# DeltaNet chain order: three one-product inversion items in a row, projection pieces in front of them

## The chip, the cores and the metric

The kernel runs on one core of one Trainium2 chip. The metric is the device time of one execution in microseconds (us). The kernel before took 3042.96 us, the median of three runs (3038.2 to 3044.3).

## The reference, cut to what matters

The model is a backbone of two layers over 128 context tokens and 256 latent tokens (384 in all, D = 2048, everything in f32). Layer 0 is attention, layer 1 a bidirectional gated DeltaNet with 16 key heads and 32 value heads. The change touches layer 1 alone. There each chunk of tokens needs the inverse of a unit lower triangular matrix:

```python
a_mat = (jnp.where(strict, jnp.einsum('bhnid,bhnjd->bhnij', kb, k) * decay, 0.0)
         + jnp.eye(DN_CHUNK, dtype=jnp.float32))
rhs = jnp.concatenate([v * beta[..., None], kb * jnp.exp(gc)[..., None]], axis=-1)
sol = lax.linalg.triangular_solve(a_mat, rhs, left_side=True, lower=True, unit_diagonal=True)
```

Besides, layer 1 has a large projection, `proj = h @ w_in`, with 2048 rows and 12416 columns of weights, a convolution of width 5 over the tokens (`short_conv`), the scan over the chunks, and an output projection.

## The kernel before

**Staging.** The kernel is a row of phases, each written once for every engine: modulation vectors, attention with its projection, the output projection, and then layer 1. Layer 1 has `dnP` (one turn: the projection of the first head), `dn0` (a loop of 8 turns), half of the output projection (`outA`), `dn1` (a loop of 7 turns) and `dnE` (one turn: the last head's chain). A turn of `dn0` and `dn1` does two things at once: the projection of the next head, which needs nothing of this turn, and the chain of this head, which is a long row of small dependent products. In `dnP` there is no chain, in `dnE` no projection.

**Projection pieces.** Weights come as halves of 128 x 1024 f32 through four slots. A head has 12 halves, numbered 0 to 11 (k). For a better precision, ScalarE copies each half into `w_hi` (`split_hi`, L405), and VectorE makes `w_lo` = raw - `w_hi` (`split_lo`, L413). TensorE multiplies a half in 8 pieces (FILL = 8); a piece is three matmuls of 128 x 384 (L445, L446, L447). I write 7.0 for piece 0 of half 7. With the first piece of half k, ScalarE and VectorE have in their order the split of half k + 3, which ScalarE may begin when TensorE has finished half k - 1. Tied to further pieces there are the copies of a finished tile into `padded` (L945, L946), the five taps of the convolution on VectorE (the first is L1262, the others L1264; a tap stands at pieces 0, 2, 4, 6 and then 0 again), and the SiLU of the result on ScalarE (L951).

**The chain's inversion.** A turn has three chunks (c = 0, 1, 2) of 128 tokens, and for each of them four matrices of 128 x 128 (two directions, two value heads). The stages are in `INVERT`: ct, then p2/p2t, p4/p4t/x1, p8t/x2, x3, xt0, and three Newton steps of t and then xn/xt; at the end res and xf. An item `("invert", stage, c)` does one stage of one chunk. Its products are four matmuls or transposes of 128 x 128 each (L766 and L774), that go to one of four PSUM banks used in a ring. A product's bank is free when the product four before it has been read. After t, VectorE computes d = 2 - t (L1347, tile `inv_d`), and xn and xt of the same chunk need that d. After xn and xt, ScalarE copies to SBUF (L934), and the next t of that chunk needs the copies.

**What sets the order.** `_chain` is a list of (weight, item). `merge` puts the 96 pieces of the projection among the items in proportion to the weights: an item of weight w has about w pieces ahead of it. Every engine walks through the resulting list `DN_PLAN` in its order, and each engine works strictly in the order in which its instructions are written. Here the stages with one product are x3, xt0, t1, t2, t3, res and xf (seven of them), and in the plan before they read piece, item 0, piece, item 1, piece, item 2.

Of the kernel before, what the change touches and what calls it, by code (L numbers as in the profile page):

```python
# [37 lines left out]
CHUNKS = T // P  # L38
# [111 lines left out]
INVERT = [["ct"], ["p2", "p2t"], ["p4", "p4t", "x1"], ["p8t", "x2"], ["x3"], ["xt0"]]  # L150
for _n in range(1, NEWTON + 1):
# [6 lines left out]
_chain = [(5, ("norms",)), (2.5, ("decay", 0)), (2, ("decay", 1)), (1.5, ("broad", 1)), (0, ("unit",)), (2, ("decay", 2)),  # L158
          (1.5, ("broad", 2)), (1, ("gram", 0)), (2, ("gram", 1)), (2, ("gram", 2)), (1, ("values", 0)),
          (1, ("values", 1))]  # L160
for _stage in range(len(INVERT) - 1):
    _chain += [(3 if _stage < 2 and c < 2 - _stage else 2 if _stage < 2 else 1, ("invert", _stage, c)) for c in range(CHUNKS)]
_chain += [(1, ("recall", "A"))] + [(1, ("invert", len(INVERT) - 1, c)) for c in range(CHUNKS)]
_chain += [(4, ("apply", "0")), (0, ("apply", "A")), (3, ("state", "A")), (0, ("state", "0")), (3, ("recall", "B")),
           (3, ("apply", "B")), (3, ("out",)), (0, ("squares",)), (2, ("out_norm",))]

# [1441 lines left out]
```

How the kernel before makes its waits and increments, by code:

```python
        def raw_wait(eng, phase, turn, k):  # L383
            n, _, per, _, _, _ = pos[phase]
            eng.wait_ge(raw_full[(n + k) % RAW_SLOTS], 16 * ((n + k) // RAW_SLOTS + 1) + turn * (16 * per // RAW_SLOTS))
            return (n + k) % RAW_SLOTS
# [10 lines left out]
        def split_hi(act, phase, turn, k):  # L398
            raw_n, mk = split_place(phase, turn, k)
            _, _, per, split, _, _ = pos[phase]
            act.wait_ge(raw_full[raw_n % RAW_SLOTS], 16 * (raw_n // RAW_SLOTS + 1) + turn * (16 * per // RAW_SLOTS))
            if mk >= SPLIT_SLOTS:
                act.wait_ge(s["halves_done"], mk - SPLIT_SLOTS + 1 + turn * split)
            nc.scalar.activation(w_hi[:, mk % SPLIT_SLOTS, :], raw[:, raw_n % RAW_SLOTS, :], ACT.Copy)\
                .then_inc(s["hi_ready"], 1)
# [1 line left out]
        def split_lo(dve, phase, turn, k):  # L408
            raw_n, mk = split_place(phase, turn, k)
            split = pos[phase][3]
            dve.wait_ge(s["hi_ready"], mk + 1 + turn * split)
            nc.vector.tensor_tensor(w_lo[:, mk % SPLIT_SLOTS, :], raw[:, raw_n % RAW_SLOTS, :],
                                    w_hi[:, mk % SPLIT_SLOTS, :].bitcast(F32), ALU.subtract)\
                .then_inc(consumed[raw_n % RAW_SLOTS], 1)
# [1 line left out]
        def operands_ready(pe, phase, k, part):  # L417
# [6 lines left out]
            name = f"lo{kt}" if chunk == 1 else f"y_lo{kt}"  # L424
            if known is not None:
                pe.wait_ge(steps.sems["dve"], steps.base("dve", made) + known.order[made, "dve"].index(name) + 1)
```

## Time and profile before

| | us | busy share |
|---|---|---|
| median of the runs | 3042.96 | |
| span of the profiled execution | 3035.0 | |
| TensorE (PE) | 2776.8 | 91% |
| TensorE's weight loads (PEld) | 2680.1 | 88% |
| VectorE (DVE) | 1887.6 | 62% |
| ScalarE (ACT) | 1375.1 | 45% |
| GpSimd (POOL) | 577.0 | 19% |

The page gives the span of the profiled execution, 3035.0 us, which is 8 us less than the median of the runs. The loop `dn0` starts at 1085.0 us and `dn1` at 2061.6 us, and a turn takes 102.4 us. In the timeline of an engine each row has the start, the length, the instruction, its output and inputs, and in brackets how long the engine was idle before it and who ended that. The end of a matmul is modelled, and matmuls overlap, so distances are taken from start to start.

### The profile page before, as it was taken

What the parts mean: (1) busy time and instruction counts of PE and PEld (TensorE: products, weight loads), DVE (VectorE), ACT (ScalarE), POOL (GpSimd) and SP (SyncE); (2) the same over time, 40 slices, a digit from 0 to 9 for tenths busy, and PEclk for the clock granted to TensorE, in tenths of its full rate; (3) what the DMA queues carried; (4) which work ended last, traced back from release to release, by engine and by line L of the source; (5) the groups of instructions that cost most, each with busy time, mean ns of one, the idle gap of its engine ahead of it and who ended that gap; (6) DMA issues with size and microseconds to landing.
All of it is one profiled execution on the core that took longest, in us unless ns stands there. A gap on an engine that the chain in (4) does not pass through costs nothing. (4 is left out here: it accounts for less than half of the span.)

```text
span 3035.0 us, 51975 instructions
## 1 busy us (share of the span) xinstructions
PE 2776.8 (91%) x17133; PEld 2680.1 (88%) x17133; DVE 1887.6 (62%) x3054; ACT 1375.1 (45%) x2263; POOL 577.0 (19%) x716
## 2 busy tenths in 40 slices
PE   2459999999998799999999999898999999998797
PEld 2458999999998789999999999898999999997797
DVE  3888888888843555666566656435556655665333
ACT  1033344334333545565556555324555655555422
POOL 3312222222111121122112211102211221122011
PEclk9999999999999799999999999999999999999799
DMA  8556666666643222112112222333211221121042
GB/s 239 189 198 223 232 229 229 227 233 231 220 146 117 104 81 70 65 66 69 63 65 68 69 67 66 132 124 111 74 58 66 69 69 62 62 73 45 4 165 91
DMA packets 115499, 362.09 MB, mean 119 GB/s; under 512 B 29056, under 2 KB 31232, under 8 KB 114560
## 3 DMA queue, kind: packets, MB, share of 16 engines
q1 hardware_dynamic: 69408, 252.74, 24.4%
q0 software_dynamic: 21200, 87.04, 8.6%
q10 hardware_dynamic: 24848, 21.76, 2.6%
q8 instruction: 24, 0.39, 0.1%
q14 instruction: 19, 0.16, 0.0%
HBM read 345.76 MB, written 15.73 MB: 119 GB/s over the span
## 5 line engine op out<-in xcount | busy, mean ns | idle before, releaser
L445 PE MATMUL bank<-h_hi,w_hi 128*128 128x384 f32 x2576 | 964.4, 374 | 49.0 <-DVE h_lo L1106 34.3
L447 PE MATMUL bank<-h_hi,w_lo 128*128 128x384 f32 x2576 | 872.8, 339 | 0.0
L446 PE MATMUL bank<-h_lo,w_hi 128*128 128x384 f32 x2576 | 870.1, 338 | 0.0
L413 DVE TENSOR_TENSOR w_lo<-raw,w_hi 128x1024 fp32r<-128x1024 f32 x418 | 542.3, 1299 | 436.1 <-ACT w_hi L405 399.6
L405 ACT ACTIVATE w_hi<-raw 128x1024 fp32r<-128x1024 f32 x418 | 442.1, 1060 | 457.2 <-PE bank L447 428.9
L445 PEld LDWEIGHTS bank<-h_hi,w_hi 128*128 128x128 f32 x2576 | 491.6, 191 | 72.2 <-issue 45.4
L446 PEld LDWEIGHTS bank<-h_lo,w_hi 128*128 128x128 f32 x2576 | 492.5, 191 | 13.5 <-issue 7.2
L447 PEld LDWEIGHTS bank<-h_hi,w_lo 128*128 128x128 f32 x2576 | 488.3, 190 | 0.0
L1071 DVE SCALAR_TENSOR_TENSOR ada_terms<-raw_ada,cond_rows 128x1024 f32<-128x1024 f32 x256 | 312.7, 1221 | 11.2 <-DMA raw_ada<-in_late 6.7
L445 PE MATMUL bank<-y_hi,w_hi 128*128 128x384 f32 x768 | 262.8, 342 | 29.2 <-DVE y_lo L1176 22.0
L446 PE MATMUL bank<-y_lo,w_hi 128*128 128x384 f32 x768 | 261.8, 341 | 0.0
L447 PE MATMUL bank<-y_hi,w_lo 128*128 128x384 f32 x768 | 261.7, 341 | 0.0
L1462 POOL TENSOR_TENSOR qk_sq<-conv 128x386 f32<-128x386 f32 x34 | 27.6, 831 | 942.4 <-PE bank L716 908.6
L571 PE MATMUL bank<-cond,raw 128*128 128x2 f32 x384 | 84.8, 354 | 107.1 <-DMA raw<-in_stream 56.5
L571 PEld LDWEIGHTS bank<-cond,raw 128*128 128x128 f32 x384 | 83.3, 331 | 108.5 <-DMA raw<-in_stream 57.9
L1264 DVE SCALAR_TENSOR_TENSOR conv<-padded,conv_w,conv 128x386 f32<-128x386 f32 x256 | 169.2, 661 | 13.1 <-DVE conv L1264 9.0
L445 PEld LDWEIGHTS bank<-y_hi,w_hi 128*128 128x128 f32 x768 | 147.6, 192 | 31.4 <-issue 23.2
L934 ACT ACTIVATE inv_g<-bank 128x512 fp32r<-128x512 f32 x240 | 143.2, 597 | 46.8 <-PE bank L774 41.5
L1071 DVE SCALAR_TENSOR_TENSOR ada_terms<-raw,cond_rows 128x1024 f32<-128x1024 f32 x80 | 125.3, 1567 | 53.3 <-ACT cond L831 32.5
L1347 DVE SCALAR_TENSOR_TENSOR inv_d<-bank,twice 128x512 fp32r<-128x512 f32 x144 | 96.0, 686 | 100.2 <-PE bank L766 100.2
L1410 POOL DMA_DIRECT2D raw_ada<-in_late x128 | 68.8, 538 | 448.8 <-DVE ada_terms L1071 357.6
L446 PEld LDWEIGHTS bank<-y_lo,w_hi 128*128 128x128 f32 x768 | 147.5, 192 | 0.0
(216 smaller groups left out, 4410.7 us busy)
## 6 DMA issues: line engine op xcount, KB each, us to landing
raw<-in_stream SPq DMA_DIRECT2D x482, 512.0 KB, 3.3
raw_ada<-in_late POOLq DMA_DIRECT2D x128, 512.0 KB, 3.7
x_kept<-y POOLq DMA_DIRECT2D x2, 3072.0 KB, 9.8
y<-x_kept POOLq DMA_DIRECT2D x2, 3072.0 KB, 10.2
bias<-in_rpb ACTq DMA_DIRECT2D x16, 256.0 KB, 6.2
S<-in_state ACTq DMA_DIRECT2D x16, 256.0 KB, 2.6
out_state_out<-s_out ACTq DMA_DIRECT2D x16, 256.0 KB, 2.1
y<-in_x ACTq DMA_DIRECT2D x1, 3072.0 KB, 21.0
```

The costliest lines, as they stand in the source:

```text
L405: nc.scalar.activation(w_hi[:, mk % SPLIT_SLOTS, :], raw[:, raw_n % RAW_SLOTS, :], ACT.Copy)\
L413: nc.vector.tensor_tensor(w_lo[:, mk % SPLIT_SLOTS, :], raw[:, raw_n % RAW_SLOTS, :], w_hi[:, mk % SPLIT_SLOTS, :].bitcast(F32), ALU.subtr ...
L445: nc.tensor.matmul(bank[:, 0:T], w_hi[:, slot, w], hi[:, kt, :], start=kt == 0, stop=False)
L446: nc.tensor.matmul(bank[:, 0:T], w_hi[:, slot, w], lo[:, kt, :], start=False, stop=False)
L447: last = nc.tensor.matmul(bank[:, 0:T], w_lo[:, slot, w], hi[:, kt, :], start=False, stop=kt == KT - 1)
L571: mm = nc.tensor.matmul(bank[:, 2 * tile:2 * tile + 2], weights[:, j * P:(j + 1) * P], cond[:, kt, :], start=kt == 0, stop=kt == KT - 1)
L934: done("act", name, nc.scalar.activation(dst, src, ACT.Copy))
L1071: i = nc.vector.scalar_tensor_tensor(ada_terms[:], weights, 1.0, cond_rows[:, g, half * HALF:(half + 1) * HALF], ALU.mult, ALU.mult, accum ...
L1264: i = nc.vector.scalar_tensor_tensor(dst, src, w, dst, ALU.mult, ALU.add)
L1347: done("dve", f"{name}_{c}", nc.vector.scalar_tensor_tensor(inv["d", c][:], src, -1.0, ident if name == "res" else two, ALU.mult, ALU.add))
L1410: pool.dma_start(raw_ada[:, k % 2, :], dram["late"][bass.ds(8 * turn + k, 1)].rearrange("a p f -> p (a f)"))\
L1462: done("pool", f"square{n}", nc.gpsimd.tensor_tensor(qk_sq[:, n, :], conv[:, n, :], conv[:, n, :], ALU.mult))
```

## The change

The list `_chain` is made with other weights. In a stage with one product per chunk, from x3 on, the three items have the weights 3, 0, 0 where they had 1, 1, 1. The same is done with the last stage, xf. The sum of the weights stays at 91.5, and no instruction is added or taken away.

```diff
--- before.py
+++ after.py
@@ -159,8 +159,12 @@
           (1.5, ("broad", 2)), (1, ("gram", 0)), (2, ("gram", 1)), (2, ("gram", 2)), (1, ("values", 0)),
           (1, ("values", 1))]
 for _stage in range(len(INVERT) - 1):
-    _chain += [(3 if _stage < 2 and c < 2 - _stage else 2 if _stage < 2 else 1, ("invert", _stage, c)) for c in range(CHUNKS)]
-_chain += [(1, ("recall", "A"))] + [(1, ("invert", len(INVERT) - 1, c)) for c in range(CHUNKS)]
+    if len(INVERT[_stage]) == 1 and _stage >= 2:
+
+        _chain += [((CHUNKS, 0, 0)[c], ("invert", _stage, c)) for c in range(CHUNKS)]
+    else:
+        _chain += [(3 if _stage < 2 and c < 2 - _stage else 2 if _stage < 2 else 1, ("invert", _stage, c)) for c in range(CHUNKS)]
+_chain += [(1, ("recall", "A"))] + [((CHUNKS, 0, 0)[c], ("invert", len(INVERT) - 1, c)) for c in range(CHUNKS)]
 _chain += [(4, ("apply", "0")), (0, ("apply", "A")), (3, ("state", "A")), (0, ("state", "0")), (3, ("recall", "B")),
            (3, ("apply", "B")), (3, ("out",)), (0, ("squares",)), (2, ("out_norm",))]
```

In the plan the seven stages now read piece, piece, piece, item 0, item 1, item 2. All else stands where it stood: the stages with two and three products, and all that comes before x3 and behind xf. For t2 and t3 `merge` gives:

```
before  [xn1_2/xt1_2] 6.7 [t2_0] 7.0 7.1 [t2_1] 7.2 [t2_2] 7.3 [xn2_0/xt2_0]
after   [xn1_2/xt1_2] 6.7 7.0 7.1 7.2 [t2_0] [t2_1] [t2_2] 7.3 [xn2_0/xt2_0]
before  [xn2_2/xt2_2] 7.6 [t3_0] 7.7 [t3_1] 8.0 [t3_2] 8.1 [xn3_0/xt3_0]
after   [xn2_2/xt2_2] 7.6 7.7 8.0 [t3_0] [t3_1] [t3_2] 8.1 [xn3_0/xt3_0]
```

**TensorE at t3, in a turn of `dn0`.** A row of three with 128x384 is a piece, and `inv_x0,inv_mtr0` is t3 of chunk 0. Before:

```order
L766 MATMUL bank2<-inv_x0_73,inv_mtr0_95 128x128 x4
L445 MATMUL bank0<-h_hi,w_hi 128x384
L446 MATMUL bank0<-h_lo,w_hi 128x384
L447 MATMUL bank0<-h_hi,w_lo 128x384
L513 REGISTER_ALU
L766 MATMUL bank3<-inv_x1_78,inv_mtr1_98 128x128 x4
L438 REGISTER_ALU
L445 MATMUL bank1<-h_hi,w_hi 128x384
L446 MATMUL bank1<-h_lo,w_hi 128x384
L447 MATMUL bank1<-h_hi,w_lo 128x384
L513 REGISTER_ALU
L766 MATMUL bank4<-inv_x2_83,inv_mtr2_101 128x128 x4
```

After (the lines stand four further down in the file):

```order
L442 REGISTER_ALU
L449 MATMUL bank1<-h_hi,w_hi 128x384
L450 MATMUL bank1<-h_lo,w_hi 128x384
L451 MATMUL bank1<-h_hi,w_lo 128x384
L517 REGISTER_ALU
L770 MATMUL bank2<-inv_x0_73,inv_mtr0_95 128x128 x4
L517 REGISTER_ALU
L770 MATMUL bank3<-inv_x1_78,inv_mtr1_98 128x128 x4
L517 REGISTER_ALU
L770 MATMUL bank4<-inv_x2_83,inv_mtr2_101 128x128 x4
```

Piece 8.0 (the one with `bank1`) stood between t3_1 and t3_2, and now stands ahead of all three; 7.7 moved in the same way.

**VectorE at t2.** `inv_d0<-bank5,twice` is d of t2 for chunk 0, `w_lo` the split of half 10 that goes with piece 7.0, and L1264 (L1268) the last tap of a convolution, also of piece 7.0. Before:

```order
L1347 SCALAR_TENSOR_TENSOR inv_d0_69<-bank5,twice 128x512
L412 REGISTER_ALU
L413 TENSOR_TENSOR w_lo<-raw,w_hi 128x1024
L513 REGISTER_ALU
L1264 ISA
L1264 SCALAR_TENSOR_TENSOR conv_115<-padded_105,conv_w,conv_115 128x386
L513 REGISTER_ALU
L1347 SCALAR_TENSOR_TENSOR inv_d1_74<-bank2,twice 128x512
L513 REGISTER_ALU
L1347 SCALAR_TENSOR_TENSOR inv_d2_79<-bank3,twice 128x512
```

After:

```order
L416 REGISTER_ALU
L417 TENSOR_TENSOR w_lo<-raw,w_hi 128x1024
L517 REGISTER_ALU
L1268 ISA
L1268 SCALAR_TENSOR_TENSOR conv_115<-padded_105,conv_w,conv_115 128x386
L517 REGISTER_ALU
L1351 SCALAR_TENSOR_TENSOR inv_d0_69<-bank5,twice 128x512
L517 REGISTER_ALU
L1351 SCALAR_TENSOR_TENSOR inv_d1_74<-bank2,twice 128x512
L517 REGISTER_ALU
L1351 SCALAR_TENSOR_TENSOR inv_d2_79<-bank3,twice 128x512
```

The split and the tap stood behind d of chunk 0, and now stand ahead of it.

**VectorE at t3.** The split is that of half 11, with piece 8.0, and L1262 (L1266) is the first tap of the next tile. Before:

```order
L1347 SCALAR_TENSOR_TENSOR inv_d0_69<-bank2,twice 128x512
L513 REGISTER_ALU
L1347 SCALAR_TENSOR_TENSOR inv_d1_74<-bank3,twice 128x512
L412 REGISTER_ALU
L413 TENSOR_TENSOR w_lo<-raw,w_hi 128x1024
L460 REGISTER_ALU
L513 REGISTER_ALU
L1262 ISA
L1262 TENSOR_SCALAR conv_115<-padded_105,conv_w 128x386
L513 REGISTER_ALU
L1347 SCALAR_TENSOR_TENSOR inv_d2_79<-bank4,twice 128x512
```

After:

```order
L416 REGISTER_ALU
L417 TENSOR_TENSOR w_lo<-raw,w_hi 128x1024
L464 REGISTER_ALU
L517 REGISTER_ALU
L1266 ISA
L1266 TENSOR_SCALAR conv_115<-padded_105,conv_w 128x386
L517 REGISTER_ALU
L1351 SCALAR_TENSOR_TENSOR inv_d0_69<-bank2,twice 128x512
L517 REGISTER_ALU
L1351 SCALAR_TENSOR_TENSOR inv_d1_74<-bank3,twice 128x512
L517 REGISTER_ALU
L1351 SCALAR_TENSOR_TENSOR inv_d2_79<-bank4,twice 128x512
```

The split and the tap stood behind d of chunks 0 and 1, and now stand ahead of all three.

## Rows read from the trace of the kernel before

**Rows 1.** The page's first line: span and instructions.
```profile
span 3035.0 us, 51975 instructions
```

**Rows 2.** TensorE groups by line: count | busy us, mean ns | idle before.
```profile
L766 PE MATMUL bank<-inv_d,inv_g 128*128 128x128 f32 x768 | 107.2, 262 | 0.0
```

**Rows 3.** Windows: length, busy us (count) per engine, clock, DMA share, GB/s.
```profile
1494.90:1597.40 102.50, 100.99 (x678) 96.44 (x677) 62.96 (x108) 58.42 (x105) 21.34 (x25) 1.00 0.20 66
2779.00:2870.00 91.00, 74.49 (x400) 66.83 (x398) 35.46 (x75) 42.81 (x81) 15.76 (x18) 0.76 0.03 8
```

**Rows 4.** Timeline, TensorE, turn from 1494.9, second step: start us, us, instruction.
```profile
1552.42 0.61 PE L766 MATMUL bank<-inv_g,inv_d 128*128 128x128 f32 x4
1552.87 0.39 PE L445 MATMUL bank<-h_hi,w_hi 128*128 128x384 f32 x1
...
1553.45 0.56 PE L766 MATMUL bank<-inv_x,inv_mtr 128*128 128x128 f32 x4
1553.84 0.39 PE L445 MATMUL bank<-h_hi,w_hi 128*128 128x384 f32 x1
```

**Rows 5.** Timeline, ScalarE, same turn: splits begun with halves 7 and 8.
```profile
1554.04 1.06 ACT L405 ACTIVATE w_hi<-raw 128x1024 fp32r<-128x1024 f32 x1
...
1562.32 1.06 ACT L405 ACTIVATE w_hi<-raw 128x1024 fp32r<-128x1024 f32 x1 [0.46 <-PE bank L447]
```

**Rows 6.** Timeline, VectorE, same turn, second and third step.
```profile
1554.04 0.69 DVE L1347 SCALAR_TENSOR_TENSOR inv_d<-bank,twice 128x512 fp32r<-128x512 f32 x1 [2.21 <-PE bank L766]
1555.13 1.23 DVE L413 TENSOR_TENSOR w_lo<-raw,w_hi 128x1024 fp32r<-128x1024 f32 x1 [0.40 <-ACT w_hi L405]
1556.28 0.62 DVE L1264 SCALAR_TENSOR_TENSOR conv<-padded,conv_w,conv 128x386 f32<-128x386 f32 x1
1556.81 1.28 DVE L1347 SCALAR_TENSOR_TENSOR inv_d<-bank,twice 128x512 fp32r<-128x512 f32 x2
...
1563.41 1.23 DVE L413 TENSOR_TENSOR w_lo<-raw,w_hi 128x1024 fp32r<-128x1024 f32 x1
...
1564.88 0.69 DVE L1347 SCALAR_TENSOR_TENSOR inv_d<-bank,twice 128x512 fp32r<-128x512 f32 x1
```

**Rows 7.** Timeline, TensorE, same turn, end of half 7.
```profile
1561.94 0.34 PE L447 MATMUL bank<-h_hi,w_lo 128*128 128x384 f32 x1
1562.12 0.56 PE L766 MATMUL bank<-inv_x,inv_mtr 128*128 128x128 f32 x4
```

**Rows 8.** Timeline, TensorE, same turn: two pieces in a row.
```profile
1513.05 0.33 PE L445 MATMUL bank<-h_hi,w_hi 128*128 128x384 f32 x1
...
1513.57 0.33 PE L445 MATMUL bank<-h_hi,w_hi 128*128 128x384 f32 x1
```

**Rows 9.** Timeline, VectorE, same turn: the result TensorE waits for.
```profile
1526.79 0.67 DVE L1339 TENSOR_TENSOR inv_mt<-bank,consts 128x512 f32<-128x512 f32 x1
```

**Rows 10.** Timeline, TensorE, same turn: the waiting product, and what follows.
```profile
1527.51 0.66 PE L766 MATMUL bank<-inv_e,inv_d 128*128 128x128 f32 x4 [0.22 <-DVE inv_mt L1339]
1528.01 0.39 PE L445 MATMUL bank<-h_hi,w_hi 128*128 128x384 f32 x1
```

**Rows 11.** Timeline, TensorE, same turn: res products with a piece between.
```profile
1568.32 1.05 PE L766 MATMUL bank<-inv_x,inv_mt 128*128 128x128 f32 x8
1569.13 0.42 PE L445 MATMUL bank<-h_hi,w_hi 128*128 128x384 f32 x1
...
1569.74 1.05 PE L766 MATMUL bank<-inv_x,inv_mt 128*128 128x128 f32 x8
```

**Rows 12.** Timeline, TensorE, last chain, without pieces: res, then recall A.
```profile
2841.67 2.94 PE L766 MATMUL bank<-inv_x,inv_mt 128*128 128x128 f32 x24
2844.44 1.03 PE L704 MATMUL bank<-S,dn_qk 128*128 128x256 f32 x4
```

**Rows 13.** Timeline, TensorE, same turn: third stage, three products in a row.
```profile
1532.79 0.61 PE L766 MATMUL bank<-inv_g,inv_f 128*128 128x128 f32 x4
1533.23 0.61 PE L766 MATMUL bank<-inv_x,inv_g 128*128 128x128 f32 x4
```

## The prediction

> **What bounds the kernel now.** I read the page's first line, then TensorE's groups, then a table by stretches, and last the timelines of one turn. The profiled span is 3035.0 us [rows 1]. In one turn of the loop with chain and projection, 102.5 us long, TensorE is busy for 100.99 us at a granted clock of 1.00, VectorE for 62.96 and ScalarE for 58.42 [rows 3]. So TensorE sets the pace there, and all the others have slack; the question is only whether TensorE's own row of work gets longer or shorter, and whether it begins to wait. The Newton products xn are free of waits now: the group `inv_d,inv_g`, which holds them, stands 0.0 us idle over 768 matmuls [rows 2]. The 15 turns of `dn0` and `dn1` are touched, so 1 us in a turn is 15 us in all. `dnP` and `dnE` keep their order.
>
> **First part: TensorE's own row.** Nothing is added; the neighbours change. A product of four matmuls ahead of a piece takes 0.39 us (1553.45 to 1553.84), one behind another product 0.45 (1552.42 to 1552.87), and a piece behind a product 0.58 (1552.87 to 1553.45) [rows 4]. Of a row of three, the middle one takes 0.44 [rows 13]. A piece behind a piece takes 0.52 [rows 8]. A stage took 3 x (0.58 + 0.39) = 2.91 us; it becomes 0.58 + 2 x 0.52 + 0.39 + 2 x 0.45 = 2.91. What the pieces gain by standing together, the products lose by it. That holds for x3, t1, t2, t3 and xf, and I take it for the transposes of xt0 too, which no row shows in such a row at this clock. For res (f32, twice as long) it was 0.81 + 0.61 a pair [rows 11], 4.26 in all. The last chain shows three of them in a row in 2.77 [rows 12]; with the pieces that is 2.77 + 0.58 + 1.04 = 4.39, so +0.13. If they are as even as the others it is 0. I take +0.07, a little over 1 us in 15 turns; the ends are 0 and 2 us.
>
> What the Trainium skill says of this speaks for another price. Its page "TensorE: Matmul & The Clock Gate", section "Back-to-back issue gap", gives about 81 ns for each matmul of 128 columns in a steady stream with its weight loads. A row of products would then take 0.32 us for each, not 0.45, and each of the fourteen products that now follow another would be 0.12 us cheaper than in my sum. The trace doesn't agree: the row of three in the third stage runs at 110 ns a matmul [rows 13]. The measurement decides.
>
> **Second part: the distances.** What an item of chunk 2 waits for, and what waits for it, stays as far away as it was. Items of chunks 0 and 1 move back by two pieces and one. In front of them that is more time for what they need. Behind them it is less: t of chunk 0 stood three pieces ahead of xn of chunk 0, and now has one piece and the other two products. From xf and res the next readers stay far, and `apply 0` waits for chunk 2 in any case. So the three places t1, t2, t3 decide. There VectorE must make d of chunk 0 between the start of t_0 and the start of xn_0, which are now 0.39 + 2 x 0.45 + 0.57 = 1.86 us apart. VectorE begins 0.59 us after t_0 (1553.45 [rows 4], 1554.04 [rows 6]) and takes 0.69 [rows 6]. TensorE starts 0.05 after such an end: 1526.79 + 0.67 = 1527.46 [rows 9], and the product at 1527.51 [rows 10]. That makes 1.33, with 0.53 to spare, if VectorE is free. It works strictly in its written order, so what matters is what stands ahead.
>
> At **t1** there stand the split with 6.0 and two taps. Counted as for t3 below, split and first tap are done 2.76 us after piece 6.0 starts; the second tap takes 0.53 (1556.28 to 1556.81 [rows 6]), so VectorE is free by 3.3, or 3.5 with a short wait between the taps. TensorE starts t1_0 after 6.0, the three transposes (about 1.2), 0.6 and two pieces, 3.4 us after 6.0; VectorE is wanted at 4.0. No stall.
>
> At **t2** the split and the tap with piece 7.0 come ahead of d of chunk 0; they stood behind it. ScalarE begins this split at 1554.04, right behind its copies of xt1 [rows 5], whose product started at 1552.42 [rows 4]; the change leaves that as it is. VectorE follows at 1555.13 (split), 1556.28 (tap), 1556.81 (then d of chunk 1, now of chunk 0) [rows 6]. So d is ready at 1556.81 + 0.69 + 0.05 = 1557.55. TensorE gets to xn2_0 at 1552.87 + 0.58 (6.7) + 3 x 0.53 (7.0 to 7.2) + 1.29 (the row) + 0.57 (7.3) = 1556.90. It stalls for 0.65 us.
>
> At **t3** it is the same with piece 8.0, and worse: at t2 two pieces stand between the one with the split and the row, here none does. Let 8.0 start at time 0. The last matmul of 7.7 starts 0.18 earlier (1561.94 to 1562.12 [rows 7]), and ScalarE begins the split 0.38 after that matmul's start (1562.32 [rows 5]), so at 0.20. VectorE follows 1.09 later (1563.41), and is done with split and first tap 1.47 after that (1564.88) [rows 6]: it starts d of chunk 0 at 2.76, and TensorE may go at 2.76 + 0.74 = 3.50. TensorE is there at 0.53 + 1.29 + 0.57 = 2.39. It stalls for 1.11 us. Behind both stalls d of chunks 1 and 2 comes in time: they follow on VectorE at steps of 0.6 us, and xn_1 comes 1.5 us behind xn_0.
>
> A product that had to wait is slower itself: 0.50 us from its start to the next (1527.51 to 1528.01 [rows 10]) against 0.39 or 0.45. Twice 0.11 is 0.22 us. Between 0 and 0.22 is open, since that wait was for a bank and this one is for an operand; I take 0.22, from the nearest row.
>
> By the Trainium skill, the same page, section "Architectural detail: the array is 16× 32×32, not 1× 128×128", TensorE's queue holds 64 instructions and can pull weight loads ahead of running matmuls. The weights of xn are there early, only its moving operand is late, so this rule would hide the loads behind the wait. The sum would be about 3 us smaller. No row here shows such a case.
>
> What else is queued behind the waiting product is TensorE's whole row, and everybody follows TensorE, so nobody else gets late. Nothing gives the time back: the waits that are left in a turn (in the second stage, and at the end) lie ahead of and behind these places and hang on TensorE's own earlier products.
>
> **Sum.** A turn: 0.65 + 1.11 + 0.22 + 0.07 = 2.05 us. Times 15 it is 30.8 us. The span becomes 3035.0 + 30.8 = 3065.8, and with the 8.0 us between span and median the time is 3073.8 us, 1.0% more.
>
> **The rivals.**
> A. *One stall only, or smaller ones.* If VectorE is done sooner than the old order shows, because ScalarE or the taps have less ahead of them, or if the later one of the two stalls falls away, 0.65 to 1.2 us a turn are left: 3053 to 3062 us. Against it: every link from ScalarE's split on is taken from rows as it will be.
> B. *The row of products is cheap, and it isn't slower.* The place is the fourteen products that now follow another. If each took 0.32 us and not 0.45, a turn would give back 14 x 0.12 = 1.7 us of the 2.05, and the time would be 3048 us, within 0.2%. The point from which it decides is 0.30 us for a product. That is the rule of the page named above. Against it: 0.44 and 0.45 [rows 4, 13].
> C. *The stalls are hidden after all, no change.* That would need d to come 1.1 us earlier on VectorE. 3041 to 3046 us. Only a change that doesn't do what the two orders show would give that.
> D. *The clock.* If TensorE's pauses made the chip grant less: the stretch of the last chain, in which TensorE is busy for 74.49 of 91.00 us, has 0.76 [rows 3]; the turn has 1.00 with pauses of 1.5 us in all [rows 3], one of them 0.22 [rows 10], and would have 3.3 us of them. If each turn came down to 0.98, it would take 2 us more, and the time would be about 3104 us. A third stall at t1 is of this side too: it needs VectorE 0.5 us later than worked out, and gives 3080 to 3085.
>
> **How the numbers follow.** The forecast has 0.80, A 0.08, B 0.03, C 0.04, D with the third stall 0.05. Within the forecast, 3070 to 3078 is what the open terms allow (the waiting products 0 to 3.3 us less, res 1 us either way, a run's own spread of 3 us). The range takes in most of A above and the third stall: 3060 to 3082 us. A measurement of this kernel can tell about 0.2% (6 us) from no change. Slower: forecast, A and D, 0.92. Same: B and C in the main, 0.06. Faster: 0.02, for a row of products that is even cheaper than B.
>
> **What would show it.** In the profile after, the group `inv_d,inv_g` should have idle time ahead of it, released by VectorE's `inv_d`: some 0.5 us at t2 and 0.95 at t3 by the modelled ends (0.16 less than by the starts), 21 to 22 us in all, where there were 0.0. A turn should take 104.4 to 104.5 us. There should be none at t1. The busy time of VectorE and ScalarE should be the same as before, as should the waits in the second stage. If a turn stays at 102.4 us, the distances are wrong; if it is longer but there is no idle time at `inv_d,inv_g`, it is the row of products; if the clock of a turn is below 1.00, it is D.

## The result, and the profile after

The changed kernel took 3070.61 us (median of 4 runs, 3064.15 to 3074.21) against 3042.24 us for the kernel before beside it (4 runs). The ratio is 1.0094, with a 95% interval of 1.0078 to 1.0109: it is slower by 28 us, with the interval from 24 to 33. The forecast was 3073.8 us, 30.8 us more than before. In a later session (e6 below) the same kernel took 3081.08 us against 3037.48, 44 us more (36 to 53 by the interval).

The page of the profile after begins with these lines. TensorE's busy time is 15.6 us longer (its matmuls at a lower clock, below, are part of that); the other engines are as busy as they were, to 3 us.

```profile
span 3072.6 us, 51975 instructions
## 1 busy us (share of the span) xinstructions
PE 2792.4 (91%) x17133; PEld 2687.1 (87%) x17133; DVE 1884.8 (61%) x3054; ACT 1373.0 (45%) x2263; POOL 576.9 (19%) x716
```

The group `inv_d,inv_g`, which had no idle time ahead of it [rows 2], has 22.1 us now, all released by VectorE's `inv_d`; 21 to 22 was expected:

```profile
L770 PE MATMUL bank<-inv_d,inv_g 128*128 128x128 f32 x768 | 108.4, 271 | 22.1 <-DVE inv_d L1351 22.1
```

TensorE's timeline in the turn that begins at 1501.9 us shows both places (start us, length, instruction; in brackets the idle time before it and who ended it). These rows answer to [rows 4]. Between rows that stand here there are pieces of the projection.

```profile
1560.91 0.39 PE L449 MATMUL bank<-h_hi,w_hi 128*128 128x384 f32 x1
...
1563.05 1.45 PE L770 MATMUL bank<-inv_x,inv_mtr 128*128 128x128 f32 x12
1564.34 0.39 PE L449 MATMUL bank<-h_hi,w_hi 128*128 128x384 f32 x1
...
1565.59 0.66 PE L770 MATMUL bank<-inv_d,inv_g 128*128 128x128 f32 x4 [0.52 <-DVE inv_d L1351]
1566.09 0.61 PE L770 MATMUL bank<-inv_g,inv_d 128*128 128x128 f32 x4
...
1570.48 0.33 PE L449 MATMUL bank<-h_hi,w_hi 128*128 128x384 f32 x1
...
1571.00 1.45 PE L770 MATMUL bank<-inv_x,inv_mtr 128*128 128x128 f32 x12
1572.29 0.39 PE L449 MATMUL bank<-h_hi,w_hi 128*128 128x384 f32 x1
...
1573.98 0.66 PE L770 MATMUL bank<-inv_d,inv_g 128*128 128x128 f32 x4 [0.96 <-DVE inv_d L1351]
1574.48 0.61 PE L770 MATMUL bank<-inv_g,inv_d 128*128 128x128 f32 x4
```

The row of three t products is one line of 12 matmuls, 1563.05 to 1564.34 for t2, then one piece, 7.3, and then xn2_0 at 1565.59. A piece behind a product takes 0.57, so TensorE was ready at 1564.91: it waited 0.68 us from start to start (0.65 in the forecast). The row's own bracket gives 0.52, as it counts from the modelled end of the matmul before. For t3 it was ready at 1572.29 + 0.57 = 1572.86 and went at 1573.98: 1.12 us (1.11 in the forecast). Both products then take 0.50 us to the next (1565.59 to 1566.09), where xn2_0 took 0.39 in the kernel before (1556.90 to 1557.29). The row of weight loads (PEld) shows where the time goes:

```profile
1565.59 0.52 PEld L770 LDWEIGHTS bank<-inv_d,inv_g 128*128 128x128 f32 x4 [0.83 <-DVE inv_d L1351]
```

The loads of the waiting product begin at 1565.59, with its first matmul, and not in the pause. For xn2_1, which did not wait, they begin at 1566.95, 0.17 us ahead of its first matmul (1567.12). In the kernel the wait is written ahead of the whole product, so ahead of its first load too.

ScalarE's splits in this turn, as in [rows 5]:

```profile
1562.08 1.06 ACT L409 ACTIVATE w_hi<-raw 128x1024 fp32r<-128x1024 f32 x1
...
1570.68 1.06 ACT L409 ACTIVATE w_hi<-raw 128x1024 fp32r<-128x1024 f32 x1
```

And VectorE's row, as in [rows 6]:

```profile
1563.17 1.23 DVE L417 TENSOR_TENSOR w_lo<-raw,w_hi 128x1024 fp32r<-128x1024 f32 x1 [4.02 <-ACT w_hi L409]
1564.32 0.62 DVE L1268 SCALAR_TENSOR_TENSOR conv<-padded,conv_w,conv 128x386 f32<-128x386 f32 x1
1564.85 1.88 DVE L1351 SCALAR_TENSOR_TENSOR inv_d<-bank,twice 128x512 fp32r<-128x512 f32 x3
1571.77 1.23 DVE L417 TENSOR_TENSOR w_lo<-raw,w_hi 128x1024 fp32r<-128x1024 f32 x1 [5.04 <-ACT w_hi L409]
1572.91 0.42 DVE L1266 TENSOR_SCALAR conv<-padded,conv_w 128x386 f32<-128x386 f32 x1
1573.24 1.88 DVE L1351 SCALAR_TENSOR_TENSOR inv_d<-bank,twice 128x512 fp32r<-128x512 f32 x3
```

At 1562.08 ScalarE splits, at 1563.17 VectorE does, at 1564.32 comes the tap, and only at 1564.85 d of t2, though the product t2_0 had been started at 1563.05 and would have been ready for VectorE at about 1563.65 (0.60 us behind its start, as e4 below shows). At t3 it is the same. Each time the three d are one line of three instructions, behind the split and a tap. Piece 8.0 starts at 1570.48, and d at 1573.24, which is the 2.76 us that were worked out.

The `o_sq` product is one of the last of a turn and serves as a mark. From the first `o_sq` product of a turn to that of the next it is 104.56 us in nearly all turns, where it was 102.56 in the kernel before (the 102.4 given ahead of the prediction is a little too small): 2.00 us more, 30 us in 15 turns. One turn is different: from 2184.23 to 2293.52 it took 109.29. The table by stretches tells why (length, busy us and count of PE, PEld, DVE, ACT and POOL, clock, DMA share, GB/s):

```profile
2245.00:2255.20 10.20, 9.69 (x72) 9.14 (x70) 4.72 (x7) 5.69 (x11) 0.00 (x0) 1.00 0.16 51
2256.20:2266.20 10.00, 9.96 (x42) 9.96 (x43) 2.95 (x5) 3.26 (x6) 0.00 (x0) 0.54 0.17 52
2266.60:2276.00 9.40, 9.40 (x66) 9.20 (x66) 6.66 (x12) 1.58 (x2) 0.00 (x0) 0.97 0.16 55
2184.20:2293.50 109.30, 106.33 (x677) 101.21 (x677) 62.81 (x108) 58.33 (x105) 21.37 (x25) 0.95 0.19 63
2398.10:2502.70 104.60, 101.64 (x677) 96.50 (x677) 62.79 (x108) 58.33 (x105) 21.35 (x25) 1.00 0.20 66
```

From 2256.2 on the granted clock is 0.54 for ten microseconds: TensorE's lower level, 1.2 GHz, instead of 2.4. In these ten microseconds it does 42 matmuls, and 72 in those before. The stretch begins with the product that waited at t3 of this turn (2256.24, 0.96 us idle); the product behind it, at 2256.74, is the first slow one. A shorter one begins behind the wait at 2150.08, and costs that turn 1.6 us. In the kernel before no stretch inside the two loops is below 1.00, after their first few microseconds:

```profile
1092.00:1905.00 813.00, 801.01 (x5380) 765.34 (x5380) 501.25 (x860) 458.04 (x821) 166.26 (x183) 1.00 0.20 66
2070.00:2775.00 705.00, 694.94 (x4674) 664.39 (x4673) 436.47 (x749) 395.97 (x711) 143.35 (x154) 1.00 0.20 66
```

### The profile page after: what moved, and what is told of

Read it like the earlier page. It is cut to its first block and busy times, and to the rows that moved or that the text cites. A ratio compares the mean times of both kernels' runs of the same rounds, so it can differ in the third digit from the quotient of the medians.

```text
span 3072.6 us, 51975 instructions
## 1 busy us (share of the span) xinstructions
PE 2792.4 (91%) x17133; PEld 2687.1 (87%) x17133; DVE 1884.8 (61%) x3054; ACT 1373.0 (45%) x2263; POOL 576.9 (19%) x716
## 5 line engine op out<-in xcount | busy, mean ns | idle before, releaser
L449 PE MATMUL bank<-h_hi,w_hi 128*128 128x384 f32 x2576 | 953.6, 370 | 48.6 <-DVE h_lo L1110 33.9
L450 PEld LDWEIGHTS bank<-h_lo,w_hi 128*128 128x128 f32 x2576 | 493.0, 191 | 13.5 <-issue 7.2
L1268 DVE SCALAR_TENSOR_TENSOR conv<-padded,conv_w,conv 128x386 f32<-128x386 f32 x256 | 169.7, 663 | 17.4 <-DVE conv L1268 9.0
L938 ACT ACTIVATE inv_x<-bank 128x512 fp32r<-128x512 f32 x144 | 86.3, 599 | 149.9 <-PE bank L770 149.9
L451 PEld LDWEIGHTS bank<-y_hi,w_lo 128*128 128x128 f32 x768 | 147.8, 192 | 0.0
```

What stands on the lines that cost most here:

```text
L449: nc.tensor.matmul(bank[:, 0:T], w_hi[:, slot, w], hi[:, kt, :], start=kt == 0, stop=False)
L450: nc.tensor.matmul(bank[:, 0:T], w_hi[:, slot, w], lo[:, kt, :], start=False, stop=False)
L451: last = nc.tensor.matmul(bank[:, 0:T], w_lo[:, slot, w], hi[:, kt, :], start=False, stop=kt == KT - 1)
L938: done("act", name, nc.scalar.activation(dst, src, ACT.Copy))
L1268: i = nc.vector.scalar_tensor_tensor(dst, src, w, dst, ALU.mult, ALU.add)
```

## The experiments

Each ran beside the kernel before on the same chip. "Turn" is the usual distance of `o_sq` products in the profiled run; "wait" is the idle time ahead of the group `inv_d,inv_g`.

| | median us | before us | ratio (95%) | turn us | wait us |
|---|---|---|---|---|---|
| the change | 3070.61 | 3042.24 | 1.0094 (1.0078 to 1.0109) | 104.56 | 22.1 |
| e1 all rows but t2, t3 | 3039.92 | 3038.26 | 1.0003 (0.9993 to 1.0013) | 102.58 | 0.0 |
| e2 only t2 | 3048.73 | 3038.26 | 1.0036 (1.0023 to 1.0049) | 103.31 | 7.8 |
| e3 only t3 | 3063.83 | 3038.26 | 1.0085 (1.0068 to 1.0102) | 103.75 | 14.4 |
| e4 splits behind the rows | 3039.67 | 3038.26 | 1.0004 (0.9995 to 1.0014) | 102.54 | 0.0 |
| e5 before, split behind ct | 3024.02 | 3037.48 | 0.9958 (0.9941 to 0.9974) | 101.36 | 0.0 |
| e6 the change again | 3081.08 | 3037.48 | 1.0146 (1.0119 to 1.0173) | 104.56 | 22.1 |
| e7 e5 and SiLU last | 3010.92 | 3040.65 | 0.9907 (0.9890 to 0.9923) | 100.78 | 0.0 |
| e8 e4 and split behind ct | 3021.73 | 3040.65 | 0.9939 (0.9923 to 0.9956) | 101.35 | 0.0 |
| e9 longer wait at t3 | 3136.15 | 3040.65 | 1.0319 (1.0302 to 1.0337) | 108.3 to 109.8 | 35.0 |

**e1: the rows, but not t2 and t3.**

```diff
-    if len(INVERT[_stage]) == 1 and _stage >= 2:
+    if len(INVERT[_stage]) == 1 and _stage >= 2 and _stage not in (8, 10):
```

> The change in all stages but t2 and t3 (x3, xt0, t1, res, xf stand in rows; t2 and t3 as in the kernel before). Theory 1, the time is lost where d of chunk 0 comes behind a split on VectorE: no wait at inv_d,inv_g, a turn of 102.5 to 102.7 us, the time within 2 us of before (3040 to 3046). Theory 2, rows of products and long stretches of pieces cost by themselves (weight loads, clock): five of seven rows are left, so 20 of the 28 us stay, about 3062.

No wait, a turn of 102.58 us, and a time that can't be told from before. Five of the seven rows are in it, t1's with its d behind the split and two taps too, and they cost 0.02 us a turn. So rows of products and runs of pieces cost nothing that can be measured here, and theory 2 falls.

**e2: only t2 in a row.**

```diff
-    if len(INVERT[_stage]) == 1 and _stage >= 2:
+    if _stage == 8:
...
-_chain += [(1, ("recall", "A"))] + [((CHUNKS, 0, 0)[c], ("invert", len(INVERT) - 1, c)) for c in range(CHUNKS)]
+_chain += [(1, ("recall", "A"))] + [(1, ("invert", len(INVERT) - 1, c)) for c in range(CHUNKS)]
```

> Only t2 stands in a row, all other stages as before. Theory 1: one wait a turn at inv_d,inv_g of 0.52 us by the profile (0.68 from start to start), with the slower product behind it 0.7 to 0.8 us a turn, 11 us in all, about 3053. Theory 2: a seventh of 28 us, about 3046, whatever the wait.

TensorE's group by line:

```profile
L770 PE MATMUL bank<-inv_d,inv_g 128*128 128x128 f32 x768 | 108.8, 265 | 7.8 <-DVE inv_d L1351 7.8
```

15 waits of 0.52 us, a turn 0.75 us longer, 11 us in all. Theory 1 gave that.

**e3: only t3 in a row.** The same edit with `_stage == 10`.

> Only t3 stands in a row, all other stages as before. Theory 1: one wait a turn of 0.96 us by the profile (1.12 from start to start), 1.15 to 1.25 us a turn, 18 us in all, about 3060, and if the clock falls behind that wait as in one turn of the changed kernel, some us more. Theory 2: as for t2, about 3046.

```profile
L770 PE MATMUL bank<-inv_d,inv_g 128*128 128x128 f32 x768 | 109.6, 266 | 14.4 <-DVE inv_d L1351 14.4
```

15 waits of 0.96 us, a turn 1.19 us longer. That is 18 us; the time rose by 26 (21 to 31 by the interval). One turn of the profiled run took 106.95, 3.2 us more, and the table by stretches shows the clock fall behind the waiting product of that turn (at 1468.10), as in the changed kernel:

```profile
1458.00:1467.00 9.00, 9.00 (x69) 8.82 (x67) 4.07 (x5) 5.31 (x11) 0.00 (x0) 1.00 0.15 58
1468.20:1475.00 6.80, 6.80 (x32) 6.80 (x33) 2.19 (x4) 2.47 (x5) 0.00 (x0) 0.55 0.20 77
1475.50:1485.00 9.50, 9.50 (x67) 9.40 (x67) 6.52 (x13) 1.87 (x3) 0.00 (x0) 0.99 0.04 14
```

The turns of e1, e2 and e3 add up to the change's: 0.02 + 0.75 + 1.19 = 1.96 of 2.00 us.

**e4: VectorE's splits behind the rows.** All rows as in the change, and TensorE's order too.

```diff
+SPLIT_AT = {7: 3, 8: 1}
...
-                    if what == "part" and item[2] == 0:
+                    if what == "part" and item[2] == (SPLIT_AT.get(arg, 0) if phase != "dnP" else 0):
                         split_lo(dve, phase, turn, arg + LOOKAHEAD)
```

> The changed kernel, but VectorE makes the splits of halves 7 and 8 three pieces and one piece later, behind the row of t2 and behind the row of t3; TensorE's order is that of the changed kernel. Theory 1: no wait at t2. At t3 the first tap still stands ahead and waits for ScalarE's copies, about 1.75 us behind the start of piece 8.0, so d of chunk 0 is ready at 2.8 and TensorE is there at 2.4: a wait of 0.4 from start to start, 0.27 by the profile. A turn 0.5 to 0.6 us above before, about 3050, 20 us below the changed kernel. Theory 2: VectorE's order doesn't matter, 3070 stays.

The waits are gone, and the loss with them (the time can't be told from before), by moving two instructions a turn on VectorE and none on TensorE. That is the cause, shown from the other side. TensorE's group, then its row t3 in one turn, and VectorE's rows there:

```profile
L771 PE MATMUL bank<-inv_d,inv_g 128*128 128x128 f32 x768 | 103.9, 265 | 0.0
```

```profile
1355.76 1.45 PE L771 MATMUL bank<-inv_x,inv_mtr 128*128 128x128 f32 x12
```

```profile
1356.36 1.89 DVE L1352 SCALAR_TENSOR_TENSOR inv_d<-bank,twice 128x512 fp32r<-128x512 f32 x3 [3.81 <-PE bank L771]
1358.16 1.22 DVE L418 TENSOR_TENSOR w_lo<-raw,w_hi 128x1024 fp32r<-128x1024 f32 x1
```

VectorE makes d 0.60 us behind the start of t3, and the split comes after it. I had expected a rest of 0.27 us at t3, as I took the first tap for one that waits for the copies made with piece 8.0. It reads the tile that was copied with piece 6.0, and waits for nothing: at 1356.36 VectorE is free. That error was in the expectation alone, as in the prediction the tap came behind the split, later than those copies in any case.

**e5: the same remedy in the kernel before.** The waits that the kernel before had already, 0.80 and 0.22 us a turn in its second stage, stand behind splits on VectorE too. The second is in [rows 10], the first is this one:

```profile
1524.53 0.66 PE L766 MATMUL bank<-inv_d,inv_e 128*128 128x128 f32 x4 [0.80 <-DVE inv_e L1338]
```

```diff
+SPLIT_AT = {3: 6}
```

with the same line in VectorE's loop as in e4.

> The kernel before, but VectorE makes the split of half 3 six pieces later, behind ct of all three chunks. In the kernel before, TensorE waits for VectorE's inv_e of chunk 0 (0.80 us by the profile, 0.96 from start to start) and for inv_mt of chunk 1 (0.22), with two splits in a row just ahead of them on VectorE. If the order on VectorE is what costs there too: both waits go, 1.3 to 1.6 us a turn, 20 to 24 us in all, about 3020. If these waits hang on the gram products ahead of the splits, or come back at the taps: within 3 us of before.

```profile
L767 PE MATMUL bank<-inv_e,inv_d 128*128 128x128 f32 x384 | 59.0, 278 | 0.1
L767 PE MATMUL bank<-inv_d,inv_e 128*128 128x128 f32 x192 | 28.3, 270 | 0.2 <-DVE inv_e L1339 0.2
```

Both waits are gone from the loops, but a turn is only 1.20 us shorter, less than the 1.3 to 1.6 expected. That is 18 us in 15 turns, and the time is 13.5 us shorter; the rest is lost outside the loops, where this profiled run was longer than that of the kernel before, though the edit touches nothing there. By the starts of the same products in a turn, 1.63 us are gained up to the third stage, and 0.45 lost again there. TensorE's rows of p4 for chunks 1 and 2, and VectorE's before them:

```profile
1526.50 0.56 PE L767 MATMUL bank<-inv_f,inv_g 128*128 128x128 f32 x4
...
1528.74 0.66 PE L767 MATMUL bank<-inv_f,inv_g 128*128 128x128 f32 x4 [0.22 <-DVE inv_x L1344]
```

```profile
1520.91 3.46 DVE L414 TENSOR_TENSOR w_lo<-raw,w_hi 128x1024 fp32r<-128x1024 f32 x2
1524.30 1.44 DVE L1263 TENSOR_SCALAR conv<-padded,conv_w 128x386 f32<-128x386 f32 x1
...
1528.00 0.68 DVE L1344 TENSOR_TENSOR inv_x<-bank,inv_x 128x512 fp32r<-128x512 f32 x1
```

From p4_1 to p4_2 it is 2.24 us, where it was 1.87 (1532.39 to 1534.26 in the kernel before). p4_2 needs the bank of x1_0, which VectorE reads at 1528.00, behind two splits (3.46 us) and three taps, and ends at 1528.68. So the wait was taken away, and a part of it came back at the next bank. Of these 0.37 us the profile calls 0.22 idle, or less; in the view by lines it is a group that had 0.0 in the kernel before:

```profile
L767 PE MATMUL bank<-inv_f,inv_g 128*128 128x128 f32 x192 | 29.8, 279 | 3.1 <-DVE inv_x L1344 3.1
```

**e6: the change once more,** unedited.

> The changed kernel once more, unedited, to see whether its clock falls inside the loops again, and where. If the falls hang on the waits: they start within a few us of the wait at t3 and lie in other turns than the first time, each costs 1.5 to 5 us, and the runs differ by 5 to 10 us among each other, as 3064 to 3074 did. If they were chance of one profile: a turn of 104.56 us throughout.

The waits and the usual turn are the same to 0.01 us. One turn took 109.35 us, another one than in the first profile, and its clock falls with the waiting product at t3 (2571.57):

```profile
2560.00:2570.50 10.50, 9.98 (x74) 9.47 (x72) 4.69 (x6) 6.02 (x11) 0.00 (x0) 1.00 0.14 50
2571.60:2581.00 9.40, 9.40 (x39) 9.40 (x40) 2.89 (x5) 3.26 (x6) 0.00 (x0) 0.53 0.16 56
```

The four runs lie between 3071.93 and 3086.73 us, 15 us apart where 5 to 10 were expected, with a mean granted clock of 0.973 down to 0.968, where the runs of before beside them have 0.974 to 0.976. The slowest two have the lowest clock: 0.9685 against 0.973 is some 28 us more at the lower level, which by an estimate from these numbers costs 14 us, and these two are 12 us slower than the other two. Only one of the four was profiled, so where in the others the clock was low isn't known.

**e7: another wait of the kernel before.** At the end of a turn TensorE waits for ScalarE's `o_sq`, in e5 as in the kernel before:

```profile
L736 PE MATMUL bank<-o_sq,consts 128*128 128x384 f32 x64 | 24.9, 512 | 7.7 <-ACT o_sq L1023 7.7
```

To e5 is added:

```diff
-                    if what == "part" and item[2] == 3 and arg in (5, 7, 9, 11):
+                    if what == "part" and item[2] == (FILL - 1 if arg == 11 else 3) and arg in (5, 7, 9, 11):
```

> The kernel before with the split of half 3 behind ct, and besides ScalarE's SiLU of the last convolution (with piece 11.3) put with piece 11.7, behind o_sq and the norms. TensorE waits 0.49 us a turn for o_sq, and that SiLU of 0.53 us stands just ahead of o_sq on ScalarE. If the written order of the helper engines is the cause here too: the wait goes, 0.6 to 0.7 us a turn, 10 us in all, about 3014 where the split alone gave 3024. If o_sq is late by itself: 3024.

TensorE's group, and ScalarE's rows with `o_sq` and, 6.8 us later, the SiLU that stood ahead of it:

```profile
L737 PE MATMUL bank<-o_sq,consts 128*128 128x384 f32 x64 | 23.3, 487 | 0.7 <-ACT o_sq L1024 0.7
```

```profile
1586.36 0.87 ACT L1024 ACTIVATE o_sq<-bank 128x384 f32<-128x384 f32 x2 [1.29 <-PE bank L753]
...
1593.16 0.52 ACT L952 ACTIVATE conv<-conv 128x386 f32<-128x386 f32 x1
```

7.7 us of waiting became 0.7, which is the last turn's alone, and a turn is 0.58 us shorter than in e5. 3010.92 us is 0.9% less than the kernel before takes: the shortest time in the table.

**e8: rows, and all splits out of the way.** The change with `SPLIT_AT = {3: 6, 7: 3, 8: 1}`.

> The changed kernel with the splits of halves 3, 7 and 8 on VectorE behind ct, the row of t2 and the row of t3. If the rows themselves are free: no wait at inv_d,inv_g, a turn of 101.3 to 101.4 us as with the split of half 3 alone, 3022 to 3026. If the rows cost something that the waits hid: up to 10 us more.

A turn of 101.35 us, as e5 has without the rows. The rows bring nothing even when nothing waits at t2 and t3.

**e9: a longer wait.** Only t3 in a row, and:

```diff
+                            for n in range(3 if j == 2 and phase != "dnP" else 0):
+                                done("dve", f"again{n}", nc.vector.tensor_scalar(dst, src, w, None, ALU.mult))
+                                wait_steps(dve, turn, ("dve", f"again{n}"))
                             i = nc.vector.tensor_scalar(dst, src, w, None, ALU.mult)
```

> Only t3 in a row, and VectorE makes the first tap behind the split of half 8 four times, not once (each again waits for the one before), so that the wait at t3 is 1.4 to 1.5 us longer, 2.4 us by the profile. A turn without a fall of the clock: 105.2 us, and 3078 in all. If the length of the wait is what makes the clock fall behind it: in more turns than one of 15, each 3 to 5 us longer, and 3090 or more. If the falls don't depend on the wait: one or none, and 3078 to 3082.

The wait is 2.33 us in each turn, 1.37 more than in e3. A turn should be 103.75 + 1.37 = 105.1 us by that; all that were measured are 108.3 to 109.8. The clock falls in all 15, right at the waiting product. One of them:

```profile
1267.24 1.12 PE L770 MATMUL bank<-inv_d,inv_g 128*128 128x128 f32 x4 [2.33 <-DVE inv_d L1354]
```

```profile
1256.00:1266.50 10.50, 8.90 (x66) 8.59 (x65) 5.53 (x10) 5.29 (x10) 0.00 (x0) 1.00 0.19 62
1267.50:1276.00 8.50, 8.50 (x36) 8.50 (x37) 2.03 (x4) 3.26 (x6) 0.00 (x0) 0.50 0.01 2
1278.00:1286.00 8.00, 8.00 (x56) 7.89 (x56) 6.30 (x12) 1.58 (x2) 0.00 (x0) 1.00 0.12 40
```

Of the 95 us over the kernel before, 38 are the waits (15 x 2.56). The other 57 are put down to the clock behind them; the turns of the profiled run, 4.1 us above 105.1 on average, make it 62.

## Why the prediction was right, point by point

- **TensorE's own row.** 0.00 for each stage held (e1: 0.02 us a turn for five rows, e8). The row of t2 takes 1.29 us, as worked out. The term for res, 0.07 us a turn, was too large: in the loop of the changed kernel the row of res takes 2.60 us (1579.38 to 1581.98), and not the 2.77 of the last chain [rows 12]. That is under 1 us in all.
- **The stall at t2,** forecast 0.65 us, measured 0.68, and 0.75 a turn alone (e2). **The stall at t3,** forecast 1.11, measured 1.12, and 1.19 a turn alone (e3). **None at t1** held. That VectorE works in its written order, and the split with its tap comes ahead of d, is shown by e4, which moves only the split.
- **The product that waited,** forecast 0.50 us to the next, measured 0.50, which is 0.11 more than without a wait. The Trainium skill's page "TensorE: Matmul & The Clock Gate", section "Architectural detail: the array is 16× 32×32, not 1× 128×128", says that weight loads can be pulled ahead of running matmuls. The prediction's working from it, that the loads would be hidden in the wait, is not what this trace shows: they begin with the product, at 1565.59.
- **Rival B,** cheap rows, falls with e1 and e8: the row of three takes 1.29 us in all, 108 ns a matmul. The Trainium skill's page "TensorE: Matmul & The Clock Gate", section "Back-to-back issue gap", gives 81 ns a matmul, from which 0.32 us for a product is estimated; this trace doesn't agree.
- **Rivals A and C,** one stall or none, fell with e2 and e3: each stall is there alone, and with its full length.
- **The turn,** forecast 2.05 us longer, is 2.00.
- **Rival D,** the clock, shared a chance of 0.05 with a third stall, and was put as a small fall in every turn at once. The sum had nothing for it, since a turn of the kernel before stood at 1.00 with pauses of 1.5 us. That was the gap in the working: behind the wait of 0.96 us at t3 the clock falls now and then, and each fall costs 1.6 to 4.8 us. In the first profile there were two, 6.3 us. With the waits, 30.0, that is 36 of the 37.6 us between the two spans.
- **How near the number came** is in part luck. The waits alone were forecast as 30.8 us and are 30.0 by the turns. The medians differ by 28.4 in the first session, less than that, though the changed kernel's profiled run had two falls besides; in the second session they differ by 43.6. The time outside the turns varies too: the first `o_sq` product stands at 1184.97 us in e4, 1186.23 in the kernel before and 1194.13 in e1, whose turns are alike. So a difference of medians of a few runs can't test a term of 6 us; the turns can.
- **From span to time.** I had added 8.0 us. A run's time is 1.6 us above its span (3074.21 and 3072.6); the other 6.4 were that the profiled execution of before was faster than the median. As both kernels' medians were compared, it did no harm to the difference.

## What to carry to other kernels

An item of a planned order has two distances, to what it needs and to what needs it, and they are counted on every engine that walks the plan: before items are moved, see what else is tied to the pieces that they pass, on the helper engines too. A long instruction that nobody needs soon (here the split of a half that is used three halves later) belongs behind the short ones on which the bound engine waits, and moving it there was worth more (0.4%, and 0.9% with the SiLU) than the other order of the bound engine that was tried here. Where two orders of the bound engine's row look different, price them first from start to start; here they cost the same to 0.02 us.

## What the runs showed of the hardware that was not expected

In 4 of the 45 turns of three profiled runs (the change twice, e3) the granted clock fell to its lower level, each time behind the product that had waited 0.96 us at t3: the first slow matmuls come 0.5 to 1.3 us behind its start. Inside the loops it fell nowhere else in these runs, after their first few microseconds. With 2.33 us at the same place (e9) it fell in all 15 turns, so there the length of the pause is what counts. The pauses of 0.52 us at t2 (the change twice, e2: 45 turns) brought no fall. Nor did those of about 0.80 us in the second stage, which stand in every turn of the kernel before, the change, e1 to e4, e6 and e9; as they lie at another place in the turn, they don't show a limit between 0.80 and 0.96 us. A fall costs more than the wait that brings it: 3.2 to 4.8 us in three of the four, against 1.1. Which of the turns it hits differs from run to run, and what picks them is open.
